# A two-layer hybrid decoder: the expert stage with 2 MB weight loads, split pieces of 2048 elements, steps of 1024 columns and unrolled experts

## The diff under test

The expert stage has buffers of its own, laid over the buffers of the mixing part that are dead by then: four raw slots of 2 MB, three pairs of split buffers of 128x2048 elements. A transfer carries 2 MB (1024 columns of 512 rows, so 4 KB in a row of the source; the last step, which is 512 columns wide, takes all 1024 rows). There are 21 transfers and 42 parts to an expert. A step covers 1024 hidden columns, in four steps of 1024, 1024, 1024 and 512. The loops over steps and experts are gone from every engine: only the loop over passes is left, all else is straight code with constant offsets within the pass. The first two loads are issued when the mixing buffers beneath are free, the next two after cross-attention. The last mixing blocks no longer split expert pieces ahead. The matmuls are the same in number and shape but for a gather that was made once too often per pass, and the scatter of an expert is spread over the first six parts of the next.

```diff
--- before.py
+++ after.py
...
+HC = 1024
+SLOT = 4 * HC
+PART = SLOT // 2
+SLOTS = 4
+RING = 3
...
+MOE_LOADS = [("gate", 0, 0), ("gate", 0, 1), ("up", 0, 0), ("up", 0, 1), ("gate", 1, 0), ("gate", 1, 1),
+             ("down", 0, 0), ("down", 0, 1), ("up", 1, 0), ("up", 1, 1), ("gate", 2, 0), ("gate", 2, 1),
+             ("down", 1, 0), ("down", 1, 1), ("up", 2, 0), ("up", 2, 1), ("gate", 3, 0), ("up", 3, 0),
+             ("down", 2, 0), ("down", 2, 1), ("down", 3, 0)]
+LOADS = len(MOE_LOADS)
+PARTS = 2 * LOADS
+STEPS = 4
+PASS_LOADS = NE * LOADS
+PASS_PARTS = NE * PARTS
...
+        mhi = msb("mhi", [P, RING, PART], F32R)
+        mlo = msb("mlo", [P, RING, PART], F32R)
+        moe_only.close()
...
+        mraw = moe_only.enter_context(nc.sbuf_tensor("sb_mraw", [P, SLOTS, SLOT], F32))
+        moe_only.close()
...
+        def ring(n):
+            return mhi[:, n % RING, :], mlo[:, n % RING, :]
+        def raw_part(n):
+            return mraw[:, n // 2 % SLOTS, n % 2 * PART:(n % 2 + 1) * PART]
...
+                    def moe_load(n):
+                        e, (what, i, s) = n // LOADS % NE, MOE_LOADS[n % LOADS]
+                        w = hidden_width(i)
+                        if what == "down":
+                            src = t["moe_w2"][0, e, HC * i + 512 * s:HC * i + 512 * (s + 1), :]
+                        else:
+                            col = HC * i + (EXP if what == "up" else 0)
+                            k = 512 if w == HC else D
+                            src = t["moe_w13"][0, e, k * s:k * (s + 1), col:col + w]
+                        sp.dma_start(mraw[:, n % SLOTS, :].rearrange("p (k n) -> p k n", n=D if what == "down" else w),
+                                     src.rearrange("(k p) n -> p k n", p=P)).then_inc(m_full[n % SLOTS], 16)
+                    wait_moved(sp, "m_proj", 1, 1)
+                    sp.wait_ge(L["turn_ps"], past("turn_ps") + 4 * (TURNS.index("merged_t") + 1))
+                    sp.wait_ge(L["mem_t"], past("mem_t") + KC)
+                    moe_load(0)
+                    moe_load(1)
+                    sp.wait_ge(L["npass_ready"], 1)
+                    npass = sp.value_load(npass_i[0:1, 0:1], min_val=1, max_val=TT)
+                    sp.wait_ge(L["x_score"], past("x_score") + HEADS)
+                    sp.wait_ge(L["x_o"], past("x_o") + HEADS)
+                    with sp.Fori(0, npass) as ps:
+                        for n in range(2, PASS_LOADS + 2):
+                            if n in (2, 3):
+                                sp.wait_ge(L["m_lo"], ps * PASS_PARTS + 1)
                             else:
-                                src = t["moe_w13"][0, e, 512 * half:512 * (half + 1), bass.ts(i, HB)]
-                            sp.dma_start(raw_half(k, half, "down" if what == "down" else "rows"),
-                                         src.rearrange("(k p) n -> p k n", p=P)).then_inc(slot, 16)
-
-
-                    moe_load(0, 0, 0, "gate", 0)
-                    sp.wait_ge(L["npass_ready"], past("npass_ready") + 1)
-                    npass = sp.value_load(npass_i[0:1, 0:1], min_val=1, max_val=TT)
-                    with sp.Fori(0, npass) as ps:
-                        def expert(q, e):
-                            moe_load(q, e, 1, "up", 0)
-                            with sp.Fori(1, MOE_STEPS - 1) as i:
-                                moe_load(q, e, 2, "gate", i, i - 1)
-                                moe_load(q, e, 3, "down", i - 1, i - 1)
-                                moe_load(q, e, 4, "up", i, i - 1)
-                            moe_load(q, e, MOE_BLOCKS - 4, "gate", MOE_STEPS - 1)
-                            moe_load(q, e, MOE_BLOCKS - 3, "up", MOE_STEPS - 1)
-                            moe_load(q, e, MOE_BLOCKS - 2, "down", MOE_STEPS - 2)
-                            moe_load(q, e, MOE_BLOCKS - 1, "down", MOE_STEPS - 1)
-
-                        with sp.Fori(0, NE - 1) as e:
-                            q = ps * NE + e
-                            expert(q, e)
-                            moe_load(q + 1, e + 1, 0, "gate", 0)
-                        expert(ps * NE + (NE - 1), NE - 1)
-                        moe_load(ps * NE + NE, 0, 0, "gate", 0)
+                                sp.wait_ge(L["m_lo"], ps * PASS_PARTS + (2 * (n - SLOTS) + 3))
+                            moe_load(n)
...
-                        ff_columns(0, tokens, GATE, 1, HB, L["gate_ps"], at, lambda p: scatter(q, p - 1) if p > 0 else None)
-                        ff_columns(1, tokens, UP, 1, HB, L["up_ps"], at, between)
...
-                        with pe.Fori(2, MOE_STEPS - 1) as i:
-                            step(i, at + (i - 1) * (3 * PIECES), False)
-
-                        n = q * MOE_STEPS + MOE_STEPS - 1
-                        f = MOE_BLOCKS - 4
-                        pe.wait_ge(L["silu_done"], past("silu_done") + n)
-                        ff_columns(f, tokens, GATE, 1, HB, L["gate_ps"], at, at_piece(1, lambda: ff_turn(1, HB, n - 1)))
-                        pe.wait_ge(L["hidT_ready"], past("hidT_ready") + n)
-                        ff_columns(f + 1, tokens, UP, 1, HB, L["up_ps"], at, lambda p: gather(g + 1, p))
-                        ff_down(f + 2, 1, HB, n - 1, False, False, at, after=at_piece(1, lambda: ff_turn(1, HB, n)))
-                        ff_down(f + 3, 1, HB, n, False, True, at, half=1)
...
+                        def into_hidden(e, what, i, banks):
+                            w = hidden_width(i)
+                            first, parts = moe_part(what, i), 4 * w // HC
+                            if what == "gate" and i > 0:
+                                pe.wait_ge(L["m_silu"], (ps * NE + e) * STEPS + i)
+                            if what == "up" and i > 0:
+                                pe.wait_ge(L["m_hid"], (ps * NE + e) * STEPS + (i if i < STEPS - 1 else i - 1))
+                            for j in range(parts):
+                                pe.wait_ge(L["m_lo"], ps * PASS_PARTS + (e * PARTS + first + j + 2))
+                                part = [f.rearrange("p (k n) -> p k n", n=w) for f in ring(e * PARTS + first + j)]
+                                deep = KC // parts
+                                for k in range(deep):
+                                    for c in range(w // 512):
+                                        ins = product(bank[banks[c]][:, :], both(part, ALL, k, slice(c * 512, (c + 1) * 512)),
+                                                      both(hg[e % 2], ALL, j * deep + k, ALL),
+                                                      start=(j == 0 and k == 0), stop=(j == parts - 1 and k == deep - 1))
+                                ins.then_inc(L["m_used"], 1)
+                                after_part(e, first + j)
...
+                            into_hidden(e, "gate", 0, (0, 1))
+                            into_hidden(e, "up", 0, (2, 3))
+                            into_hidden(e, "gate", 1, (0, 1))
+                            out_of_hidden(e, 0)
+                            into_hidden(e, "up", 1, (2, 3))
+                            into_hidden(e, "gate", 2, (0, 1))
+                            out_of_hidden(e, 1)
+                            into_hidden(e, "up", 2, (2, 3))
+                            into_hidden(e, "gate", 3, (0,))
+                            into_hidden(e, "up", 3, (1,))
+                            out_of_hidden(e, 2)
+                            out_of_hidden(e, 3)
...
+                        def high(e, d):
+                            n = e * PARTS + d
+                            if n >= RING:
+                                act.wait_ge(L["m_used"], ps * PASS_PARTS + (n - RING + 1))
+                            if n % 2 == 0:
+                                act.wait_ge(m_full[n // 2 % SLOTS],
+                                            (ps * (PASS_LOADS // SLOTS) + (n // 2 // SLOTS + 1)) * 16)
+                            act.activation(ring(n)[0], raw_part(n), ACT.Copy).then_inc(L["m_hi"], 1)
...
+                        for e in range(NE):
+                            for d in range(PARTS):
+                                high(e, d)
+                                if e == 0 and d == RING - 1:
+                                    gathered(0, 0)
+                                    gathered(0, 1)
+                                if e > 0 and d == 1:
+                                    outputs(e - 1)
+                                if d == 6:
+                                    silu(e, 0)
+                                if d == 12:
+                                    hidden_turned(e, 0)
...
+                        def low(e, d):
+                            n = e * PARTS + d
+                            dve.wait_ge(L["m_hi"], ps * PASS_PARTS + (n + 1))
+                            hi, lo = ring(n)
+                            dve.tensor_tensor(lo, raw_part(n), hi.bitcast(F32), ALU.subtract).then_inc(L["m_lo"], 1)
...
```

(154 more changed lines are left out.)

349 lines of the change are left out of this document (148 added, 201 removed).

## The program it belongs to

```python
def swiglu(h, w13, w2):
    gate, up = jnp.split(h @ w13, 2, axis=-1)
    return (jax.nn.silu(gate) * up) @ w2

def moe_swiglu(h, router, w13, w2):
    logits = (h @ router).astype(jnp.float32)
    top_val, top_idx = lax.top_k(logits, TOP_K)
    top_w = jax.nn.softmax(top_val, axis=-1)
    gate = jnp.sum(jax.nn.one_hot(top_idx, N_EXPERTS, dtype=jnp.float32) * top_w[..., None],
                   axis=-2).astype(h.dtype)
    out = jnp.zeros_like(h)
    for e in range(N_EXPERTS):
        out = out + gate[..., e:e + 1] * swiglu(h, w13[e], w2[e])
    return out

# per layer: x + hybrid_mixer(...), then x + cross_attention(...), then
#   x + swiglu(...) in layer 0, x + moe_swiglu(...) in layer 1; one rms_norm at the end
```

## Where the time went without the edit

| what | before |
|---|---|
| time, median of 3 runs | 2280.38 us (2279.94 to 2284.75) |
| the profiled execution, own time / span | 2282.23 us / 2280.1 us |
| TensorE clock granted, mean of the span | 0.98 |
| busy: TensorE / weight loads / VectorE / ScalarE | 94% / 74% / 68% / 61% |
| main DMA queue | 516.19 MB, 245696 packets |
| HBM rate over the span | 227 GB/s |
| chain that ended last, by engine | PE 55%, DVE 15%, DMA 14%, ACT 9%, issue 7% |

### One profiled run, no edit

The page is one execution under the profiler, slowest core; times in us unless marked ns, Lnnn a source line. Parts: engine busy times, 40 slices in busy tenths (PEclk is TensorE's granted clock), DMA queues, the critical chain, the costliest instruction groups (busy, mean ns, idle before and its releaser), DMA issues.

```text
span 2280.1 us, 30051 instructions
## 1 busy us (share of the span) xinstructions
PE 2134.6 (94%) x10182; PEld 1678.8 (74%) x10182; DVE 1556.2 (68%) x1876; ACT 1395.0 (61%) x1707; POOL 22.5 (1%) x54
## 2 busy tenths in 40 slices
PE   6999999979998999999969999999999999999997
PEld 5865778868877866778857777777776777767775
DVE  3755565545544935664458888788888888888887
ACT  4656545544435646645447777676777777777676
POOL 2100000000000000000000000000000000000000
PEclk9999999989999999999979999999999999999999
DMA  4542445335543532445329999899998999989996
GB/s 151 169 148 93 148 148 173 124 111 194 193 152 93 184 130 75 166 159 174 111 104 339 327 321 347 281 342 317 336 342 293 344 312 343 326 300 346 311 348 243
DMA packets 247213, 519.85 MB, mean 228 GB/s; under 512 B 8600, under 2 KB 43552, under 8 KB 247120
## 3 DMA queue, kind: packets, MB, share of 16 engines
q1 hardware_dynamic: 245696, 516.19, 66.5%
q0 software_dynamic: 1136, 1.43, 0.3%
q10 hardware_dynamic: 288, 1.05, 0.1%
HBM read 517.59 MB, written 1.05 MB: 227 GB/s over the span
## 4 chain that ended last, share of the span: by engine, by line
PE 55%; DVE 15%; DMA 14%; ACT 9%; issue 7%; DVEq 0%; SPq 0%; ACTq 0%; POOLq 0%
PE bank L690 16%; PE bank L692 15%; PE bank L691 15%; DMA sb_raw<-in_moe_w_dram 14%; DVE sb_wlo L1635 8%; ACT sb_whi L1211 6%; PE bank L1087 1%; PE bank L871 1%; PE bank L867 1%; PE bank L1102 1%; DVE sb_qk L1726 1%; PE bank L852 1%; DVE sb_Hlo L1976 1%; DVE sb_Blo L1625 1%; PE bank L933 1%
## 5 line engine op out<-in xcount | busy, mean ns | idle before, releaser
L1635 DVE TENSOR_TENSOR sb_wlo<-sb_raw,sb_whi 128x1024 fp32r<-128x1024 f32 (+1 forms) x985 | 1190.3, 1218 | 582.3 <-ACT sb_whi L1211 569.2
L1211 ACT ACTIVATE sb_whi<-sb_raw 128x1024 fp32r<-128x1024 f32 (+1 forms) x985 | 1032.7, 1056 | 670.7 <-PE bank L692 486.5
L690 PE MATMUL bank<-sb_whi,sb_Bhi 128*128 128x512 f32 (+1 forms) x1216 | 508.8, 418 | 31.8 <-DVE sb_wlo L1635 18.9
L692 PE MATMUL bank<-sb_whi,sb_Blo 128*128 128x512 f32 (+1 forms) x1216 | 474.5, 390 | 0.0
L691 PE MATMUL bank<-sb_wlo,sb_Bhi 128*128 128x512 f32 (+1 forms) x1216 | 473.9, 390 | 0.0
L690 PE MATMUL bank<-sb_whi,sb_Hhi 128*128 128x512 f32 x1112 | 447.2, 402 | 21.0 <-DVE sb_Hlo L1976 7.2
L692 PE MATMUL bank<-sb_whi,sb_Hlo 128*128 128x512 f32 x1112 | 435.7, 392 | 0.0
L691 PE MATMUL bank<-sb_wlo,sb_Hhi 128*128 128x512 f32 x1112 | 435.0, 391 | 0.0
L690 PEld LDWEIGHTS bank<-sb_whi,sb_Bhi 128*128 128x128 f32 x1216 | 229.9, 189 | 132.9 <-DVE sb_wlo L1635 70.4
L690 PEld LDWEIGHTS bank<-sb_whi,sb_Hhi 128*128 128x128 f32 x1112 | 209.3, 188 | 99.3 <-issue 28.5
L692 PEld LDWEIGHTS bank<-sb_whi,sb_Blo 128*128 128x128 f32 x1216 | 229.6, 189 | 50.8
(11 more groups left out here) (301 smaller groups left out, 1494.3 us busy)
## 6 DMA issues: line engine op xcount, KB each, us to landing
sb_raw<-in_moe_w_dram SPq DMA_DIRECT2D x338, 1024.0 KB, 5.1
sb_raw<-in_w_in_dram SPq DMA_DIRECT2D x64, 1024.0 KB, 5.1
sb_raw<-in_ffn_w_dram SPq DMA_DIRECT2D x30, 1024.0 KB, 5.0
sb_raw<-in_x_wkv_dram SPq DMA_DIRECT2D x16, 1024.0 KB, 5.3
sb_raw<-in_gla_proj_dram SPq DMA_DIRECT2D x8, 1024.0 KB, 5.0
sb_raw<-in_m_proj_dram SPq DMA_DIRECT2D x8, 1024.0 KB, 5.0
sb_raw<-in_w_out_dram SPq DMA_DIRECT2D x8, 1024.0 KB, 5.0
sb_raw<-in_x_wq_dram SPq DMA_DIRECT2D x8, 1024.0 KB, 5.2
```

What stands on the lines that cost most here:

```text
L690: pe.matmul(ps, stationary[0], moving[0], start=start, stop=False)
L692: return pe.matmul(ps, stationary[1], moving[0], start=False, stop=stop)
L1211: act.activation(split_piece(whi, k, p, kind, w)[0:rows], raw_piece(k, p, kind, w)[0:rows], ACT.Copy)\
L1635: dve.tensor_tensor(split_piece(wlo, k, p, kind, w)[0:rows], raw_piece(k, p, kind, w)[0:rows], split_piece(whi, k, p, kind, w)[0:rows].bit ...
```

## Timing with the edit

New time over old: 0.9679, so faster.

| | before | after |
|---|---|---|
| median | 2282.57 us (4 runs, 2279.94 to 2284.76) | 2209.3 us (4 runs, 2207.57 to 2210.41) |
| ratio, 95% interval | | 0.9679 [0.9662, 0.9696] |
| the profiled execution, own time / span | 2282.23 / 2280.1 us | 2208.49 / 2206.4 us |
| TensorE clock granted | 0.98 | 0.98 |

The account below looks back on a forecast made before the run. The prediction took transfers (992 us), with TensorE (986 us) close by, to bound the expert stage. Adding 25 us of stalls, less a few for loads ahead, plus 5, gave about 1013 us; kernel 2218 us, range 2198 to 2248 us.

Parts of the forecast that it names:

- TensorE and the transfers both nearly fill the stage, and what lies above them is coupling between the rings: Expert stage: TensorE needs 986 us, transfers 992 us; the stage is 80 to 90 us above either floor through coupling.
- 8 MB of raw buffers keep a late split from delaying the next transfer: Expert-stage transfers: 8 MB of raw buffers replace three of 1 MB, so late splits no longer delay the next transfer.
- The larger transfer: Expert-stage loads: 2 MB transfers were named only as a risk of lowering the rate to 316 GB/s.
- Half the pieces save 50 us of VectorE and double the slack of the split ring: Expert-stage splitting: 336 fewer pieces at about 0.15 us save 50 us of VectorE; the three-deep ring's slack in time doubles.
- Loop turns go, some 4 us for each pair of experts: Expert-stage loops: one turn per pair of experts, TensorE 4 us less busy in a window with a turn; these go.
- The sum: Expert stage: 992 us floor plus 25 us stalls, less loads ahead, plus 5 us: about 1013 us, 62 us less.
- gathers and scatters, put at 29 us: Expert stage on TensorE: 16 matmuls an expert per gather, 0.89 us for eight, and scatters of 0.46 us each.
- the 25 us of stalls: Expert stage: 25 us added to the 992 us floor because TensorE and the transfers are so close to each other.
- the 9 us that it took off for the loads made ahead: Start of the expert stage: 8 MB loaded ahead takes a few us off the 1017 us.
- Added time: Ends of the expert stage: first part split only after routing, about 3 us, and larger tail part, about 2 us.
- The 2 us for the larger part in the tail: Tail of the expert stage: a 2048-element part stands there, about 2 us more.
- Transfers or the fetch of straight code might fall to 316 GB/s: Expert-stage transfers: 2 MB transfers or instruction fetch lower the rate; 1115 us, kernel 2320 us; slower had chance 0.04.

## Afterwards

### Why the prediction was right

The main cause of the gain is the depth of the raw ring, and the second, which counts only once the first is there, the length in time of the split ring. In the changed kernel, three raw transfers of 1 MB in place of 8 MB of raw slots took 2285.6 us against 2209.3 us, that is all of the gain. Three split pieces of 1024 elements in place of three of 2048 took 2248.4 us, 39 us of it. With both back it took 2288.1 us. Read the other way, the deep raw ring alone brings 40 us (2288.1 to 2248.4 us), the longer split ring alone nothing measurable, and on top of the deep raw ring 39 us more.

Point by point:

- **TensorE and the transfers both nearly fill the stage, and what lies above them is coupling between the rings.** Right. Some 72 us of TensorE's stalls are gone, and of its waits for splits, 81.3 us of its weight loads alone before, none of note is left in the stage. The forecast was 2218 us with 2198 to 2248 us as its range; 2209.3 us were measured.
- **8 MB of raw buffers keep a late split from delaying the next transfer.** Right: without it nothing is gained. With three transfers of 1 MB put back, a turn (landing, copy, subtraction) took 9.2 us or more for 3.15 MB where it was read, and the stage got 325 GB/s on average; with the deep ring it gets 349 GB/s, and ScalarE waits for TensorE and no longer for transfers.
- **The larger transfer.** Transfers of 1 MB, eight ahead, took 2209.66 us, so the size gives nothing. The Trainium skill ("DMA: Bandwidth & Descriptors", Bandwidth) advises batches of 1 MiB or more for at least 75% of peak. The transfers before already had 1 MB each, and the runs show that the number ahead made the difference: three ahead took 2285.6 us, eight ahead 2209.66 us.
- **Half the pieces save 50 us of VectorE and double the slack of the split ring.** The slack is what counts, the saving is not. Six pieces of 1024 elements, with none of the instruction cost saved, took 2209.04 us. The slack is worth 39 us, the saved VectorE time nothing, since VectorE was not the engine that set the end.
- **Loop turns go, some 4 us for each pair of experts.** The turn is there (5.5 us of "issue" in the chain at 1451 us), but written out as straight code, the kernel before took 2277.95 us, a ratio of 0.9986 [0.9975, 0.9996]. Its three turns, some 12 us by the forecast, give some 3 us (1 to 6 us). That the rings still set the pace behind them is the likely reason: the waits for transfers are nearly unchanged, 131.3 against 139.7 us from 1200 to 2150 us. The Trainium skill ("Runtime: NRT & Kernel Launch", Instruction fetch mechanics) says that a taken branch outside the prefetched pages stalls the fetch. The pause in this trace fits; what removing it gave is the runs' to say.
- **The sum.** This is the step that missed, and the time came out close by some luck, as errors of both signs nearly cancel. The forecast took the 992 us of the transfers as the floor, with TensorE's 986 us just under it. In fact TensorE is the floor, and it needs 1007 us: it ran with next to no stall from 1184.11 to 2191.02 us. The mis-sized term is gathers and scatters, put at 29 us: the trace counts 32 instructions to a gather, not 16, and two to a scatter (256 and 64 for eight experts, below), 1.78 us for 16 of them in a gather and 0.86 us for a scatter in the stream, 56 us for eight experts. Seven of them lie between first and last product, 49 us; with 26 us of transposes taken off too (0.87 us for eight), 932 us are left for the 4032 matmuls, 0.231 us each, where 927 were forecast. In return the 25 us of stalls that the forecast added, and the 9 us that it took off for the loads made ahead, were both nothing. The stage before was also longer than forecast, 1083 us from first to last product where the forecast had 1075 us, so that 73 us were gained where 62 us were forecast.
- **Added time.** The first part is indeed split only after routing, for which the forecast had 3 us. This cost nothing: from a multiplication in the routing to the first product there are 14.1 us before and 14.0 us after. That the first product starts 3.5 us later nearly matches the 3 us, by luck, and has another source: the changed kernel is 0.3 us late at 350 us, 3.1 us at 685 us, where the first layer's output is added, and 3.6 us at the routing. Why is not shown; the five other runs with the changed kernel's body reach this multiplication 3.5 to 5.3 us later than the kernel before, and the kernel before as straight code does not. The 2 us for the larger part in the tail did not appear; the tail is 1.2 us shorter.
- **Transfers or the fetch of straight code might fall to 316 GB/s.** They did not: 349 GB/s on average from 1250 to 2150 us.

TensorE's groups in the stage after, by line (busy us, mean ns, idle before), with the counts that were misread:

```profile
L1111 PE MATMUL psum<-sb_cum,sb_xn 128*128 128x128 f32 x256 | 32.6, 283 | 4.0 <-DVEq L2153 4.0
L1126 PE MATMUL psum<-sb_e,sb_cum 128*128 128x512 f32 x64 | 32.4, 594 | 0.8 <-ACT sb_e L1625 0.8
```

Steps of 1024 columns were not put back alone. With both rings as they were, the straight code with steps of 1024 columns (and the new order of loads) had a ratio of 1.0015 and the one with steps of 512 a ratio of 0.9986, so nothing speaks for the steps by themselves. The wider steps also make a row of the source 4 KB long where gate and up had 2 KB: with both rings as they were, 291 MB came in 82657 packets in place of 122761, at the same 324 GB/s. Whether steps and longer rows pay with deep rings stays open. So does how deep the raw ring must be between 3 and 8 MB.

### What to carry to other kernels

When two resources both nearly fill a stage, look at the rings between them as loops: add up one turn (landing, each engine that must finish before the buffer is free) and divide the ring's bytes by it. Take this rate as the best case: here three buffers of 1 MB with 361 GB/s by the sum held 324 GB/s, as some landings are late and the engines have other work. A ring that holds less than the slowest engine needs, here 324 GB/s against the 350 GB/s that TensorE could use, costs all that lies between. Until it was deeper, unrolling gave some 3 us here and a longer second ring nothing measurable. Then look at the next ring in the same way, in time and not in number of buffers: six small pieces did what three large ones did.

### What the runs showed of the hardware

- A matmul on plain float32 operands, as in the gathers and scatters, stands in the trace as two instructions, and 512 columns of it take 0.86 us in the stream; each of the three fp32r matmuls of a product takes 0.23 us.
- Halving the splitting instructions saves 0.15 us of VectorE for each one dropped (2.29 us for 2048 elements against twice 1.22 us) and 0.2 us of ScalarE (1.92 us against twice 1.06 us), but the time stayed the same: 2209.3 us and 2209.04 us.
- Reading at 349 GB/s on average over 900 us, with slices at 367 GB/s, did not slow TensorE: its matmuls kept 0.23 us, and the granted clock stood at 1.00, the higher level (2.4 GHz), in every window read from 1190 to 2190 us, in which it had work with next to no pause.
- A pause can cost clock: in the turn of the outer loop at 1451 us TensorE waited 2.98 us, and the granted clock was 0.84 from 1460 to 1470 us and 1.00 from 1470 us on. In the same 10 us of the straight code it was 1.00. Behind the third turn it was 0.83 (2000 to 2010 us), behind the second it stayed at 1.00 (1720 to 1750 us).
- Transfers of 1 MB from SyncE's queue landed in a median of 5.1 us with up to three in flight or unsplit and of 5.9 us with up to eight, those of 2 MB in 8.3 us with up to four.
